# Two-layer hybrid trunk: queries turned two heads to a block, keys' parts turned once

## What was changed

Queries: TensorE now turns the unrounded query, two heads to a 128x128 block, 4 transposes for a tile into one PSUM bank instead of two. ScalarE rounds out of PSUM into the hi halves (two copies of 64 partitions), and VectorE subtracts out of PSUM into the lo halves (two operations of 64 partitions). Keys: each part stands once in `ks`, 2 transposes for a tile, and ScalarE writes each part to both halves with four copies. On VectorE the last gate operation `gate_z(3)`, `q_lo` of tiles 2 and 3, and that of the context's queries now stand behind the maxima or normalisations of the attention's units 0, 1, 2 and 6; tiles 0 and 1 stay before the attention. The context's queries are turned after the scores of unit 4 instead of unit 1.

```diff
 def z_turns(l, br):
-    ... 14: ("qT", 2, 4), 15: ("qT", 3, 4)}      # (1, "A")
+    ... 14: ("qT", 2, 4), 15: ("qT", 3, 5)}
-    ... 13: ("qT", 2, 2), 15: ("qT", 3, 4)}      # the others
+    ... 13: ("qT", 2, 4), 15: ("qT", 3, 5)}
 # TensorE
                         if what == "kT":
-                            transpose_blocks((br, "kT", t), lambda i: ks[:, t, i // 2, i % 2, :, :]..., 2 * KV)
+                            transpose_blocks((br, "kT", t), lambda v: ks[:, t, v, :, :]..., KV)
                         else:
-                            pe.wait_ge(q_ready[l], bi * T + t + 1)
-                            transpose_blocks((br, "qT", t), lambda i: tokq[:, t, i, :, :]..., NH)
+                            pe.wait_ge(pre_done[l], bi * T + t + 1)
+                            transpose_blocks((br, "qT", t), lambda j: tokq[:, t, 0, 2 * j:2 * j + 2, :]..., NH // 2)
-                        if s == 1:
+                        if s == 4:
                             turned("qT", LT)
 # ScalarE
-                def q_rounded(br, t):
-                    act.copy(tokq[:, t, :, 0, :].bitcast(F32R), tokq[:, t, :, 1, :]).then_inc(q_hi[here[0]], 1)
                     def turned(what, t):
                         if what == "kT":
-                            act.copy(kT[:, :, :, tile_cols(SLOT[t])]..., bank((br, "kT", t))...)
+                            for a in range(2):
+                                for e in range(2):
+                                    ins = act.copy(kT[e * HD:(e + 1) * HD, :, a, tile_cols(SLOT[t])],
+                                                   src[a * HD:(a + 1) * HD])
                         else:
-                            act.copy(qT[:, :, tile_cols(t)], pair((br, "qT", t), P))
+                            for e in range(2):
+                                half = slice(e * HD, (e + 1) * HD)
+                                ins = act.copy(qT[half, e::2, tile_cols(t)], src[half])
+                            ins.then_inc(q_hi[l], 1)
-                            if s == 1:
+                            if s == 5:
                                 turned("qT", LT)
 # VectorE
 def k_lo(br):
-                        for e in range(2):
-                            ins = dve.tensor_tensor(ks[:, t, :, 1, e, :], src, ks[:, t, :, 0, e, :], ALU.subtract)
+                        dve.tensor_tensor(ks[:, t, :, 1, :], src, ks[:, t, :, 0, :], ALU.subtract)
 def q_lo(br, t):
-                    dve.tensor_tensor(tokq[:, t, :, 1, :], tokq[:, t, :, 1, :], tokq[:, t, :, 0, :], ALU.subtract)
+                    for e in range(2):
+                        half, other = (slice(a * HD, (a + 1) * HD) for a in (e, 1 - e))
+                        ins = dve.tensor_tensor(qT[other, e::2, tile_cols(t)], src[half],
+                                                qT[half, e::2, tile_cols(t)].bitcast(F32), ALU.subtract)
 # VectorE, before the attention's units (not layer 1, branch A)
                         q_path(br, 0)
                         q_path(br, 1)
-                        q_lo(br, 0)
                         q_path(br, 2)
-                        q_lo(br, 1)
                         gate_z(0)
                         q_path(br, 3)
-                        q_lo(br, 2)
                         gate_z(1)
                         q_path(br, 4)
-                        q_lo(br, 3)
-                        q_lo(br, 4)
+                        q_lo(br, 0)
+                        q_lo(br, 1)
                     gate_z(2)
-                    gate_z(3)
 # VectorE, in the loop over units, after maximum(s) and normalise(s - 1)
+                        if s == 0:
+                            gate_z(3)
+                        if s in (1, 2):
+                            q_lo(br, s + 1)
+                        if s == 6:
+                            q_lo(br, LT)
```

More of the change, by code:

```diff
@@ L205, in z_turns @@
         return {3: ("qT", 0, 4), 5: ("qT", 1, 6), 8: ("kT", 0, 4), 9: ("kT", 1, 5), 10: ("kT", 2, 2),
-                11: ("kT", 3, 3), 12: ("kT", 4, 2), 13: ("kT", 5, 3), 14: ("qT", 2, 4), 15: ("qT", 3, 4)}
+                11: ("kT", 3, 3), 12: ("kT", 4, 2), 13: ("kT", 5, 3), 14: ("qT", 2, 4), 15: ("qT", 3, 5)}
     return {2: ("kT", 0, 4), 3: ("kT", 1, 5), 4: ("kT", 2, 6), 5: ("kT", 3, 7), 6: ("kT", 4, 4),
-            7: ("kT", 5, 5), 8: ("qT", 0, 4), 10: ("qT", 1, 2), 13: ("qT", 2, 2), 15: ("qT", 3, 4)}
+            7: ("kT", 5, 5), 8: ("qT", 0, 4), 10: ("qT", 1, 2), 13: ("qT", 2, 4), 15: ("qT", 3, 5)}
 OUT_FIRST = (0, 1, 2)
@@ L301, in plan_layer @@
                         b = b ^ other if b < 4 else b
-                        psum.take((br, what, t), *((b,) if what == "kT" else (b, b + 1)))
+                        psum.take((br, what, t), b)
             if br == "C":
@@ L311, in plan_layer @@
                     psum.take((br, "S", s), *((2 * (s % 2), 2 * (s % 2) + 1) if br == "A" else (s % 3,)))
-                if s == 1:
-                    psum.take((br, "qT", LT), *((6, 7) if br == "A" else (4, 5)))
+                if s == 4:
+                    psum.take((br, "qT", LT), 7 if br == "A" else 5)
                 if s == NL:
@@ L473, in trunk_kernel @@
         yT = at("yT", [P, 2, 4, TOK], F32R, y_at)
-        tokq = at("tokq", [P, T, NH, 2, HD], F32, y_at)
+        tokq = at("tokq", [P, T, 2, NH, HD], F32, y_at)
         tokqk = at("tokqk", [P, T, 2, MH * HD], F32, y_at)
@@ L502, in trunk_kernel @@
         pT = at("pT", [P, 2, T, 4, P], F32, arena + 23040)
-        ks = at("ks", [P, T + 1, KV, 2, 2, HD], F32, arena + 79360)
+        ks = at("ks", [P, T + 1, KV, 2, HD], F32, arena + 79360)
         edges = at("edges", [P, 6, P], BF16, arena + 87552)
@@ L575, in trunk_kernel @@
         q_hi = each("q_hi")
-        q_ready = each("q_ready")
         k_hi = each("k_hi")
@@ L1177, in turned @@
                             pe.wait_ge(k_ready[l], bi * (T + 1) + t + 1)
-                            transpose_blocks((br, "kT", t), lambda i: ks[:, t, i // 2, i % 2, :, :]
-                                             .rearrange("p a d -> p (a d)"), 2 * KV)
-                        else:
-                            pe.wait_ge(q_ready[l], bi * T + t + 1)
-                            transpose_blocks((br, "qT", t),
-                                             lambda i: tokq[:, t, i, :, :].rearrange("p a d -> p (a d)"), NH)
+                            transpose_blocks((br, "kT", t), lambda v: ks[:, t, v, :, :].rearrange("p a d -> p (a d)"), KV)
+                        else:
+                            if br == "C" and t == LT:
+                                wait_done(pe, (br, "q", t))
+                            else:
+                                pe.wait_ge(pre_done[l], bi * T + t + 1)
+                            transpose_blocks((br, "qT", t), lambda j: tokq[:, t, 0, 2 * j:2 * j + 2, :]
+                                             .rearrange("p a d -> p (a d)"), NH // 2)
                     def gate_path():
@@ L1635, in of_q @@
                     wait_full(act, (br, "q", t))
-                    act.mul(tokq[:, t, :, 1, :], bank((br, "q", t)).rearrange("p (h d) -> p h d", h=NH),
+                    act.mul(tokq[:, t, 0, :, :], bank((br, "q", t)).rearrange("p (h d) -> p h d", h=NH),
                             1.0 if br == "A" else SCALE).then_inc(*done((br, "q", t)))
-                def q_rounded(br, t):
[L1641 to L1645, removed]
-                    act.copy(tokq[:, t, :, 0, :].bitcast(F32R), tokq[:, t, :, 1, :]).then_inc(q_hi[here[0]], 1)
                 if l == 0:
@@ L1680, in k_rounded @@
                             src = kv_of[:, t, 0, :] if t < T else cached[:, bi, 0, :]
-                            act.copy(ks[:, t, :, 0, :, :].bitcast(F32R),
-                                     src.rearrange("p (v d) -> p v d", v=KV).unsqueeze(2)
-                                     .to_broadcast([P, KV, 2, HD])).then_inc(k_hi[l], 1)
+                            act.copy(ks[:, t, :, 0, :].bitcast(F32R), src.rearrange("p (v d) -> p v d", v=KV))\
+                                .then_inc(k_hi[l], 1)
                     def turned(what, t):
@@ L1687, in turned @@
                         if what == "kT":
-                            act.copy(kT[:, :, :, tile_cols(SLOT[t])].rearrange("p v a q -> p (v a) q"),
-                                     bank((br, "kT", t)).rearrange("p (v q) -> p v q", v=4))\
-                                .then_inc(*done((br, "kT", t)))
-                        else:
-                            act.copy(qT[:, :, tile_cols(t)], pair((br, "qT", t), P)).then_inc(*done((br, "qT", t)))
+                            src = bank((br, "kT", t))[:, 0:KV * P].rearrange("p (v q) -> p v q", v=KV)
+                            for a in range(2):
+                                for e in range(2):
+                                    ins = act.copy(kT[e * HD:(e + 1) * HD, :, a, tile_cols(SLOT[t])],
+                                                   src[a * HD:(a + 1) * HD])
```

(40 more changed lines are left out.)

## The computation

```python
qa = apply_rope(rms_norm(q_heads(qa, ATT_KV, ATT_GROUP), qk_gain[0]), cos, sin)   # 8 heads of 64
ka = apply_rope(rms_norm(kv_heads(ka, ATT_KV), qk_gain[1]), cos, sin)             # 2 heads of 64
ya = merge_heads(attend_blocks(qa, concat(ka, ck_a), concat(va, cv_a), None))
qw, kw = apply_rope(qw), apply_rope(kw)                                           # branch C, no norm
yw = merge_heads(attend_band(qw, kw, vw, ck_w, cv_w, sink))                       # |i - j| <= 128
merged = sum(gb * ((yb * silu(zb)) @ w_branch[i]) for ...)
```

## The kernel as it stood

| | |
|---|---|
| time, median of 3 runs | 1532.2 us (1531.83 to 1533.98) |
| profiled execution, its own time | 1532.98 us |
| its span in the trace | 1531.2 us, granted TensorE clock 0.999 |
| TensorE matmul busy | 1496.7 us (98%), 8879 matmuls |
| VectorE busy | 745.8 us (49%) |
| ScalarE busy | 462.6 us (30%) |
| GpSimd busy | 644.8 us (42%) |
| chain that ended last | TensorE 82%, VectorE 8%, GpSimd 3%, issue 2%, ScalarE 2% |

### Its profile

The page is one execution under the profiler, slowest core; times in us unless marked ns, Lnnn a source line. Parts: engine busy times, 40 slices in busy tenths (PEclk is TensorE's granted clock), DMA queues, the critical chain, the costliest instruction groups (busy, mean ns, idle before and its releaser), DMA issues.

```text
span 1531.2 us, 22234 instructions
## 1 busy us (share of the span) xinstructions
PE 1496.7 (98%) x8879; PEld 1235.8 (81%) x8879; DVE 745.8 (49%) x1431; ACT 462.6 (30%) x1027; POOL 644.8 (42%) x573
## 2 busy tenths in 40 slices
PE   8999999999999999999999999999999999999997
PEld 6798788896788887888878977888868888878886
DVE  5596710556423335622497585116581136371257
ACT  1147710146400133311144485002571003242010
POOL 3461045730155453155773400456214554423662
PEclk9999999999999999999999999999999999999999
DMA  9420012317226322025431100223211551211421
GB/s 337 113 83 29 1 55 82 92 54 249 95 76 96 77 69 76 29 69 179 130 121 42 47 27 2 83 69 100 97 43 55 96 96 58 69 49 56 165 83 69
DMA packets 85096, 130.80 MB, mean 85 GB/s; under 512 B 16957, under 2 KB 33793, under 8 KB 84993
## 3 DMA queue, kind: packets, MB, share of 16 engines
q1 hardware_dynamic: 82752, 124.13, 28.0%
q10 hardware_dynamic: 2240, 5.24, 0.9%
HBM read 120.96 MB, written 6.30 MB: 83 GB/s over the span
## 4 chain that ended last, share of the span: by engine, by line
PE 82%; DVE 8%; POOL 3%; issue 2%; ACT 2%; DMA 1%; POOLq 0%; DVEq 0%; SPq 0%; ACTq 0%
PE pb L1068 56%; PE pb L1201 6%; PE pb L1327 4%; PE pb L1276 3%; PE pb L1093 3%; PE pb L1244 2%; PE pb L1012 2%; PE pb L1251 1%; PE pb L1504 1%; DVE ks L2162 1%; POOL slot_T L894 1%; PE pb L1369 1%; DVE pr L2324 1%; DVE xh L2682 0%; PE pb L1229 0%
## 5 line engine op out<-in xcount | busy, mean ns | idle before, releaser
L1068 PE MATMUL pb<-wsp,act_T 128*128 128x512 f32 x3048 | 712.6, 391 | 4.6 <-POOL wsp L894 2.3
L1068 PEld LDWEIGHTS pb<-wsp,act_T 128*128 128x128 f32 x3048 | 568.1, 188 | 129.2 <-issue 7.1
L891 POOL CAST wsp<-raw 128x1024 fp32r<-128x1024 f32 x128 | 136.6, 1067 | 660.0 <-PE pb L1068 571.1
L894 POOL TENSOR_TENSOR wsp<-raw,wsp 128x512 fp32r<-128x512 f32 x268 | 361.4, 1370 | 10.2
L1068 PE MATMUL pb<-wsp,yT 128*128 128x512 f32 x720 | 165.7, 389 | 0.0
L1068 PEld LDWEIGHTS pb<-wsp,yT 128*128 128x128 f32 x720 | 135.0, 188 | 27.9
L2635 DVE SCALAR_TENSOR_TENSOR mt<-tg,pb 128x512 f32<-128x512 f32 x40 | 27.4, 685 | 209.4 <-PE pb L1068 208.6
L1927 ACT ACTIVATE tg<-pb 128x512 f32<-128x512 f32 x60 | 36.0, 600 | 288.3 <-PE pb L1068 288.3
L1276 PE MATMUL pb<-ident,pr 128*128 128x128 f32 x480 | 73.5, 274 | 3.3 <-ACT pT L1816 2.3
L2635 DVE SCALAR_TENSOR_TENSOR merged<-tg,pb 128x512 f32<-128x512 f32 x20 | 13.8, 688 | 119.9 <-PE pb L1068 119.9
L2324 DVE TENSOR_SCALAR pr<-pr,rden 128x640 f32<-128x640 f32 (+2 forms) x128 | 69.0, 539 | 4.6
(11 more groups left out here) (302 smaller groups left out, 1937.9 us busy)
## 6 DMA issues: line engine op xcount, KB each, us to landing
raw<-in_w_in SPq DMA_DIRECT2D x112, 512.0 KB, 3.6
raw<-in_w_mod SPq DMA_DIRECT2D x32, 512.0 KB, 4.5
raw<-in_w_branch SPq DMA_DIRECT2D x24, 512.0 KB, 3.6
raw<-in_w_out SPq DMA_DIRECT2D x16, 512.0 KB, 3.6
stage<-in_w_mod SPq DMA_DIRECT2D x28, 256.0 KB, 7.4
raw<-in_w_in SPq DMA_DIRECT2D x16, 256.0 KB, 5.0
xh<-in_x_sample SPq DMA_DIRECT2D x6, 512.0 KB, 6.2
out<-xh ACTq DMA_DIRECT2D x5, 512.0 KB, 2.9
```

What stands on the lines that cost most here:

```text
L891: pool.tensor_copy(hi, raw[:, p % 3, :, 0:width]).then_inc(raw_hi, 1)
L894: ins = pool.tensor_tensor(lo[:, j, :], raw[:, p % 3, j, 0:width], hi[:, j, :].bitcast(F32), ALU.subtract)
L1068: mm = pe.matmul(dst, lhs(a, k, t), w[:, wa, j, 0:width], start=(k == 0 and n == 0), stop=(i == count - 1 and j == 1 and n == 2))
```

## Timing with the edit

About level: a run takes 0.49% more time than it did.

The changed kernel took 1540.65 us (median of 4 runs, 1539.62 to 1542.35) against 1532.17 us, 8.5 us slower where 9 us faster was forecast. The ratio on record is 1.0049, 95% interval [1.0036, 1.0062]; the ratio of the two medians, 1.0055, lies inside it. Its profiled execution was the slowest of the four: 1542.35 us, span 1540.6 us, mean granted clock 0.988 (0.999 before).

The account below looks back on a forecast made before the run. The prediction took TensorE, busy 98% of the span, to bound the kernel. 15.2 us of transposes plus 1 us from the gate, less 7 us of new idle, gave about 9 us less: 1523.0 us, between 1518.0 and 1529.0.

Parts of the forecast that it names:

- The work taken from TensorE: Half of the query and key transposes go, at the pace of their weight loads: 15.2 us of TensorE, all on the path.
- an earlier gate operation: Before the attention VectorE's work shrinks, so the gate operation TensorE waited for (1.6 us in all) comes earlier: 1 us gained.
- The size of a remainder: A query remainder on VectorE, as two operations of 64 partitions instead of one of 128 (0.706 us), was estimated at 1.4 us.
- the term for the attentions' starts: 5.0 us more VectorE work in seven units: new TensorE idle 2.5 us per branch A, 1 us per C, 7 us in all.
- The case for the other side: 5.0 us paid fully in four attentions, plus 1 us each for ScalarE's copies: 24 against 16 us, 1540 us; slower: 0.07.

## Review

### Why the prediction was wrong

The main cause: each attention now has 5.0 us more VectorE work in its first seven units, where VectorE sets the pace: the gate's last operation, 0.82 us, and three query remainders (the low parts of a tile's queries) of 1.39 us each. The attentions became 4.2 to 5.4 us longer, 18.4 us in sum (254.1 to 272.5 us), about 3 us of it through TensorE's clock, which fell in their starts. That outweighs the 10.4 us that the halved turns gave in the gate paths, the stretches of the gate product ahead of each attention. With one of the three remainders moved ahead of the units the kernel took 1532.35 us instead of 1540.65.

- **The work taken from TensorE** was forecast as 15.2 us, all on the path. The turns did go: 128 matmuls fewer. The gate paths, where most of them stood, became 10.4 us shorter; three gave 3.0 to 4.0 us each (3.03 us in branch C for 28 turns fewer, 0.11 us a turn, about the forecast pace), the one of layer 1's branch A only 0.4 us. There TensorE waited 2.5 us for a gate operation (0.9 us before), because VectorE had the first two tiles' remainders ahead of it, and the clock then fell too. Of the forecast 1 us from an earlier gate operation 0.7 us came, in layer 0's branch A; layer 1's lost 1.6 us.
- **The size of a remainder** was forecast as 1.4 us and measured 1.39 us: two operations of 64 partitions with 512 elements each cost twice one of 128 partitions with 512 (0.689 us each, where one took 0.706 us). Half the partitions saved nothing. (The Trainium skill, "Perfetto Trace Analysis", section "Optimizing Scalar/DVE Operations", charges every Scalar and DVE instruction a data-access overhead and says that larger operations can improve throughput where the engine is saturated; the trace agrees on the overhead: with 8 of 128 columns, a sixteenth of the elements, the pair still took 0.39 us.)
- **The step that failed is the term for the attentions' starts**, 2.5 us of new TensorE idle for each branch A and 1 us for each branch C, 7 us in all, because idle time and TensorE's units in flight would absorb some. They absorbed little: the measured cost was 5.35 and 4.27 us in A, 4.20 and 4.53 us in C, 18.4 us in all; with the clock held up by filler turns it was still 15.1 us, three quarters of the 20 us added. In branch A the scores of unit s + 2 need the exponent of unit s, so a late maximum stops TensorE after two units. The third score bank did not shelter C, since there TensorE waited on other banks: 1.98 us for the one that tile 3's remainder held, 0.98 us for the gate's.
- **The clock was not in the sum at all.** It was at its full level in all four starts before; after the change TensorE's waits brought it to half for several microseconds in each. With filler turns in the waits the clock stayed at 1.00 and the kernel took 1537.77 us, its attentions 269.2 us in sum: about 3 us of the loss is the clock's, and 15.1 us are there without it. With one remainder of 1.39 us moved into VectorE's idle time ahead of the units, the clock stayed up in three of four starts and the kernel took 1532.35 us, the time before the change, 8.3 us less.
- **The case for the other side**, that the 5.0 us are paid in full four times and the kernel ends at 1540 us, is nearly what happened (1540.65 us); it was named and given 7% though the profile showed VectorE busy 9.60 of 11.00 us in just those units. That its time came out so well is luck: it set 24 us against 16 us, measured were 18.4 us against 10.4 us, and the two errors cancel. No run takes out by itself what it added for ScalarE's small copies. With the keys' half of the change alone (1534.4 us) TensorE did wait for them, 2.88 us in one gate path; the whole change shows no such wait there.

Putting the gate's operation and the remainders of tiles 2 and 3 back ahead of the units did not cure it (1537.19 us). The old remainder was made in token order, before the turn, in time that VectorE had; the new one is made from the turned query, so that of the last tile cannot start before the gate path ends, and takes twice as long. Moving the context's turn back to unit 1 gave 1537.71 us, a smaller part.

The start times of the maxima show how the delay builds up in layer 0's branch A. With the filler turns, the clock at 1.00 throughout, it grows by 0.7 us behind the gate's operation, by 1.2 us behind the remainder of tile 2, by 1.6 us behind that of tile 3 and by 1.1 us around the context's queries, to 4.8 us in all. With the remainders thinned to 8 of 128 columns (0.39 us each; 1533.08 us) the steps of tiles 2 and 3 shrink to 0.1 and 0.6 us, and the gate's 0.7 us stay; 0.9 us more come while the clock is at half. The last step stays at 0.9 us although its remainder is thin too: ScalarE's copy of the context's queries, 1.16 us, now stands between the exponents of units 5 and 6. With that copy back at unit 1 and the remainder whole the step was 1.2 us, so either of the two seems enough to keep it.

What stays open: the shares of the copy and of the remainder in that last step, how the steps divide in branch C, and what ScalarE's other small copies cost.

### What to carry to other kernels

Work saved on the busiest engine is worth what the stage gives back: look, at the start of each pipelined loop, for the engine that sets the pace there, and count what is put between its first iterations at full price; here nothing behind them made it up but 0.5 us in branch C. A transformation that moves an operation from before a transfer to behind it changes its earliest start, not only its cost. And a few short waits close together, here of 0.6 to 1.3 us, can cost the clock of the busiest engine as well.

### What the runs showed of the hardware

- The granted clock fell with no long wait ahead of it: in layer 0's branch A the waits were of 1.25, 0.61 and 1.12 us. With one remainder moved ahead and nearly the same idle time over 20 us (4.70 against 4.56 us there), it did not fall.
- Short transposes of the identity in the waits were enough to hold it at 1.00 in all four starts.
- The normalisation of unit 0, 128x640, took 1.25 us before the change and 1.26 us after it, the later ones 0.55 to 0.64 us; no run here was made to say why.
